# Four modulation blocks moved from the context tiles to the head of layer 1's attention

### Which function is being tuned?

```python
cond = jax.nn.silu(c)
cond_ctx = jax.nn.silu(c_ctx)
h, hc = x, ctx
for l in range(DEPTH):
    need_ctx = l < DEPTH - 1
    sh1, sc1, g1, sh2, sc2, g2 = jnp.split((cond @ w_mod[l] + b_mod[l])[:, None, :], 6, axis=-1)
    sh1c, sc1c, g1c, sh2c, sc2c, g2c = jnp.split(cond_ctx @ w_mod[l] + b_mod[l], 6, axis=-1)
    u = rms_norm(h, norm1_g[l]) * (1.0 + sc1) + sh1
    uc = rms_norm(hc, norm1_g[l]) * (1.0 + sc1c) + sh1c
    y, yc = token_mixers(u, uc, ...)          # neighbourhood, GQA and differential attention, convolution
    h = h + g1 * (y @ w_out[l])
    u = rms_norm(h, norm2_g[l]) * (1.0 + sc2) + sh2
    h = h + g2 * expert_choice_ffn(u, ...)
...
def mha(q, k, v, scale):
    s = jnp.einsum('bqhd,bkhd->bhqk', q, k) * scale
    p = softmax_f32(s).astype(v.dtype)
    return jnp.einsum('bhqk,bkhd->bqhd', p, v)
```

### Which lines change?

Blocks 8 to 11 are computed between the first score products of layer 1's attention, in banks 5 and 6, which the third and fourth turn use later; these turns now wait for the third and fourth block's addition. ScalarE copies these four blocks instead of VectorE. A "pick" inside the attention first pays what is owed, that is, it hands the weights' slot back as soon as the block's products are done. Block 12 stays among the context tiles, at 34.8 instead of 42.3.

```diff
--- before.py
+++ after.py
@@ -426,6 +426,11 @@
             return 2 + m if m < 4 else 6 + m % 2
 
         MOD_LATE = range(8, 13)
+        MOD_FILL = range(8, 12)
+
+        def late_bank(i):
+
+            return 5 + i % 2 if MOD_LATE[i] in MOD_FILL else 2
 
         block = ctx.enter_context(nc.Block())
 
@@ -504,7 +509,7 @@
             def mod_products(m, bank):
 
                 w = ready(at["mod", m])
-                if m in MOD_LATE:
+                if m == MOD_LATE[-1]:
                     pe.wait_ge(sig["mod_ev"], m)
                 elif m >= MOD_R[2]:
                     pe.wait_ge(sig["mod_cp"], m - 1)
@@ -678,7 +683,8 @@
                 steps += [(fill_at(f) + 2.54, "turn", i) for i, f in enumerate(at_l.fills)]
                 steps += [(pair_at(q) + 4.8, "values", q) for q in range(len(at_l.quads))]
                 if l == 0:
-                    steps += [(32.3 + 2.5 * x, "mod", x) for x in range(5)] + [(33.3 + 2.5 * x, "pick", x) for x in range(5)]
+                    steps += [(x - 0.45 - 0.07 * (x == 3), "mod", x) for x in range(4)] + [(34.8, "mod", 4)]
+                    steps += [(x + 0.45 + 0.15 * (x == 3), "pick", x) for x in range(4)] + [(35.8, "pick", 4)]
                 for _, what, i in sorted(steps):
                     if what == "scores":
                         kind, g, where, t = at_l.pairs[i]
@@ -711,6 +717,9 @@
                             owner = at_l.fills[i - 4][2]
                             done = evacuated(at_l, i - 4)
                             pe.wait_ge(s["t_act" if owner == "ACT" else "t_dve"], done[0 if owner == "ACT" else 1])
+
+                        if l == 0 and i in (2, 3):
+                            pe.wait_ge(sig["mod_ev"], MOD_FILL[i] + 1)
 
                         n = len(quad_tiles(at_l, q))
                         blocks_ = range(4 * j, min(4 * j + 4, 2 * n))
@@ -737,9 +746,10 @@
                                                start=x == 0, stop=x == len(ktiles) - 1, tile_position=(0, 64 * e))
                         mm.then_inc(s["o_mm"], 1)
                     elif what == "mod":
-                        mod_products(MOD_LATE[i], 2)
+                        mod_products(MOD_LATE[i], late_bank(i))
                     elif what == "pick":
-                        mod_pick(MOD_LATE[i], 2, MOD_TOK["context"][i % 2])
+                        pay()
+                        mod_pick(MOD_LATE[i], late_bank(i), MOD_TOK["context"][i % 2])
                 pay()
                 pe.wait_ge(s["o_ev"], s0["quads"] + len(at_l.quads))
 
@@ -1143,8 +1153,14 @@
                 steps = [(u // 2 + 1.86 + 0.01 * (u % 2), "exp", u) for u in range(2 * len(at_l.pairs))]
                 steps += [(fill_at(f) + 5.01, "turned", i) for i, f in enumerate(at_l.fills) if f[2] == "ACT"]
                 steps += [(pair_at(q) + 7.61, "out", q) for q in range(len(at_l.quads))]
+                if l == 0:
+                    steps += [(x + 1.865, "mod", x) for x in range(4)]
                 for _, what, i in sorted(steps):
-                    if what == "exp":
+                    if what == "mod":
+                        if i >= 2:
+                            act.wait_ge(sig["mod_pk"], MOD_LATE[i] - 1)
+                        mod_copy(MOD_LATE[i], late_bank(i), MOD_TOK["context"][i % 2])
+                    elif what == "exp":
                         kn = keys(at_l.pairs[i // 2])
                         act.wait_ge(s["s_max"], s0["units"] + i + 1)
                         act.activation(ex[:, i % N_EX, 0:kn], ex[:, i % N_EX, 0:kn], ACT.Exp, scale=-1.0,
@@ -1486,7 +1502,7 @@
                     steps += [(p + 2.31, "inverse", (p, 0))] if kind == "D" else [(p + 1.43 + 0.01 * i, "inverse", (p, i)) for i in range(2)]
                 steps += [(fill_at(f) + 4.76, "turned", i) for i, f in enumerate(at_l.fills) if f[2] == "DVE"]
                 if l == 0:
-                    steps += [(33.6 + 2.5 * x, "mod", x) for x in range(5)] + [(34.6 + 2.5 * x, "pick", x) for x in range(5)]
+                    steps += [(x + 2.07, "pick", x) for x in range(4)] + [(36.1, "mod", 4), (37.1, "pick", 4)]
                 for _, what, i in sorted(steps, key=lambda x: x[0]):
                     if what == "top":
                         p, x = i // 2, i % 2
@@ -1541,9 +1557,9 @@
                         n = P * min(4, 2 * len(quad_tiles(at_l, q)) - 4 * j)
                         dve.tensor_copy(pt[:, q % N_PT, 512 * j:512 * j + n], ps[:, 3 + i % 4, 0:n]).then_inc(s["t_dve"], 1)
                     elif what == "mod":
-                        mod_copy(MOD_LATE[i], 2, MOD_TOK["context"][i % 2])
+                        mod_copy(MOD_LATE[i], late_bank(i), MOD_TOK["context"][i % 2])
                     elif what == "pick":
-                        mod_add(MOD_LATE[i], 2, MOD_LATE[i] // MOD_BLOCKS, MOD_LATE[i] % MOD_BLOCKS)
+                        mod_add(MOD_LATE[i], late_bank(i), MOD_LATE[i] // MOD_BLOCKS, MOD_LATE[i] % MOD_BLOCKS)
 
                 wc = TOK if l == 0 else LAT
                 for i in range(2):
```

### What did one profiled run look like?

How to read it: one execution, slowest core, us unless ns; L and a number is a source line. 1 busy time by engine, 2 the same in 40 slices (tenths; PEclk the granted TensorE clock), 3 DMA queues, 4 the chain that set the end, 5 groups by cost and what they waited for, 6 DMA issues and landing times.

```text
span 2118.0 us, 40681 instructions
## 1 busy us (share of the span) xinstructions
PE 1933.4 (91%) x18156; PEld 1247.9 (59%) x18156; DVE 687.1 (32%) x1329; ACT 507.8 (24%) x1118; POOL 344.1 (16%) x200
## 2 busy tenths in 40 slices
PE   6999989989879999999998899979893999988896
PEld 4656656755557666666665546557642666655553
DVE  3085367762520000000002444367635111111113
ACT  4001246640402111211111311246602111110012
POOL 0004037730000111001110004038600000000000
PEclk9999989999989999999999999989996999999999
DMA  9431110062499999999996321110035999999994
GB/s 397 179 137 40 40 40 2 2 266 92 179 378 420 405 401 409 406 411 402 399 387 255 144 75 40 40 41 1 8 153 220 386 426 427 426 428 427 426 428 183
DMA packets 43738, 525.46 MB, mean 248 GB/s; under 512 B 5232, under 2 KB 5232, under 8 KB 13488
## 3 DMA queue, kind: packets, MB, share of 16 engines
q1 hardware_dynamic: 35136, 492.21, 56.2%
q0 software_dynamic: 6992, 25.43, 3.8%
q10 hardware_dynamic: 1440, 5.24, 0.6%
HBM read 506.88 MB, written 15.99 MB: 247 GB/s over the span
## 4 chain that ended last, share of the span: by engine, by line
PE 69%; DMA 11%; DVE 7%; issue 5%; PEld 3%; POOL 2%; ACT 2%; ACTq 0%; SPq 0%; DVEq 0%; PEldq 0%; POOLq 0%
PE ps L886 14%; PE ps L581 12%; PE ps L880 9%; PE ps L892 7%; PE ps L759 6%; PE ps L702 4%; PE ps L599 4%; DMA ring<-in_w_exp 3%; PE ps L1001 2%; PE ps L720 2%; POOL arena L1740 2%; PE ps L736 2%; DMA u<-in_w_exp 2%; DMA arena<-in_w_exp 2%; DVE arena L1515 2%
## 5 line engine op out<-in xcount | busy, mean ns | idle before, releaser
L581 PE MATMUL ps<-u,ring 128*128 128x512 f32 (+1 forms) x800 | 276.9, 507 | 0.0
L1740 POOL TENSOR_SCALAR arena<-arena,rsum 128x768 f32<-128x768 f32 (+3 forms) x120 | 216.5, 1819 | 291.0 <-DVE rsum L1535 241.1
L581 PEld LDWEIGHTS ps<-u,ring 128*128 128x128 f32 x800 | 151.7, 190 | 123.7 <-issue 115.7
L1664 DVE SCALAR_TENSOR_TENSOR arena<-arena,ps 128x512 f32<-128x512 f32 x40 | 27.4, 685 | 538.3 <-ACT arena L1226 538.3
L886 PE MATMUL ps<-ring,arena 128*32 128x256 f32 x3200 | 184.0, 381 | 6.2 <-PE ps L892 3.9
L880 PE MATMUL ps<-ring,arena 128*64 128x256 f32 x1408 | 161.1, 385 | 16.1 <-DMA ring<-in_w_exp 9.4
L880 PE MATMUL ps<-arena 128*64 128x256 f32 x1344 | 151.1, 380 | 13.8 <-DMA arena<-in_w_exp 10.9
L1150 ACT ACTIVATE arena<-arena,negmax 128x768 f32<-128x768 f32 (+3 forms) x160 | 129.8, 812 | 112.2 <-DVE arena L1515 91.4
L886 PEld LDWEIGHTS ps<-ring,arena 128*32 128x32 f32 x3200 | 117.5, 110 | 64.2 <-issue 13.4
L880 PEld LDWEIGHTS ps<-ring,arena 128*64 128x64 f32 x1408 | 105.0, 139 | 70.2 <-DMA ring<-in_w_exp 16.1
L702 PE MATMUL ps<-arena 64*128 64x256 f32 (+4 forms) x576 | 118.2, 518 | 26.9 <-DVE arena L1515 15.5
(11 more groups left out here) (203 smaller groups left out, 2281.5 us busy)
## 6 DMA issues: line engine op xcount, KB each, us to landing
ring<-in_w_exp SPq DMA_DIRECT2D x94, 2048.0 KB
arena<-in_w_exp SPq DMA_DIRECT2D x78, 2048.0 KB, 28.2
ring<-in_w_mod SPq DMA_DIRECT2D x20, 2048.0 KB
u<-in_w_exp SPq DMA_DIRECT2D x20, 2048.0 KB, 28.0
ring<-in_w_in SPq DMA_DIRECT2D x10, 2048.0 KB
ring<-in_w_out SPq DMA_DIRECT2D x4, 2048.0 KB
arena<-in_w_mod SPq DMA_DIRECT2D x4, 2048.0 KB, 11.9
u_rows<-arena ACTq DMA_DIRECT2D x10, 512.0 KB, 2.9
```

What stands on the lines that cost most here:

```text
L581: mm = pe.matmul(ps[:, bb, 0:n], w[:, k, P * ct:P * ct + P], u[:, k, t0:t0 + n], start=k == 0, stop=k == KD - 1)
L1740: pool.tensor_scalar(e0, e0, rsum[:, c0:c0 + 1], None, ALU.mult).then_inc(s["p_norm"], 1)
```

### How fast was the old version?

| | |
|---|---|
| median of 3 runs | 2120.46 us |
| lowest, highest | 2116.8, 2122.64 us |
| profiled execution: its time, span in the trace | 2119.77, 2118.0 us |
| TensorE busy (products) | 1933.4 us, 91% |
| VectorE, ScalarE, GpSimd busy | 687.1, 507.8, 344.1 us |
| mean granted TensorE clock | 0.972 of full speed |
| moved by DMA | 525.46 MB, mean 248 GB/s |

### What did the forecast say?

TensorE was taken as the limit among the context tiles (19.07 of 20 us busy). +1 us at the head and -7.5 later were summed to -6.5 us, giving 2113.5 us, range 2109 to 2119.5.

### What happened to the run time?

About level: a run takes 0.25% less time than it did.

The kernel after the change took 2115.48 us, median of 20 runs (2111.31 to 2120.17), against 2120.41 us (2116.8 to 2124.99, 20 runs) before: 4.9 us less, ratio 0.9975 with a 95% interval of 0.9967 to 0.9983. The forecast was 2113.5 us, in a range of 2109 to 2119.5. The profiled execution took 2112.36 us, with a mean granted clock of 0.975 (before 0.972).

A forecast was written before the change was run, and what follows sets the result against it.

The forecast's parts named there:

- +1 us at the head: Head of layer 1's attention: net loss of 1 us, the fifth score group starting at about 304 against 303.23.
- The term of the context tiles: Context tiles: four blocks take 9.6 us off TensorE; three quarters, 7.5 us, shorten the run as waits open up.
- The first fall of the clock: Attention head: half speed ahead of the first moved block, about 3.8 us in a 2.1 us gap; full by 291.
- the blocks in the gaps keep the clock up: Attention head: TensorE nearly always busy, so full speed returns by about 291, not 303; a pair costs 3.9 us, not 4.9.
- The wait for the fourth block: Attention head: transposes waiting for the fourth block's last addition lose another 1 us.
- dense work later hides some: After the head: dense work hides some of the 1 us the transposes lose; no size given.
- The strongest other side: Attention head: clock stays at half, fifth group some 13 us later, time near 2127; slower overall given 0.09.
- no block waited for its weights: Attention head: third block's weights land before 290, the fourth's follow the first block's slot; no wait for a load.

The follow-up runs named there:

- the wait filled: Changed kernel plus three unread 512-column products into bank 7 between the fourth pick and fourth turn; 2114.70 us (12 runs), ratio 0.9972.

### Why was the prediction right in its direction and wrong in some of its terms?

**The main cause.** The change takes 4.9 us off (6.0 and 7.4 us in two later comparisons) because four modulation blocks (each the products of the conditioning vector with 512 columns of weights) leave the context tiles, the last third of the pairs in layer 1's attention, where TensorE was busy 44.55 of 50.67 us. That stretch became 6.3 us shorter, in each of three traces of the changed kernel alike (44.37 to 44.39 us). With the same blocks left out of the old kernel altogether it became 7.3 us shorter, and the run took 2113.05 us against 2121.46. The head of the attention, where the blocks go, changes the time by +4.4, -1.4 and +0.1 us in those three traces (from the score products of the first pair, its score group, to those of the seventh, against 26.81 us before); what differs between the three is the course of the clock. Together the attention is 1.9, 7.8 and 6.3 us shorter in the three, 5.3 on average.

**Luck in the sum.** The forecast had +1 us at the head, and the three traces average +1.0. That is luck: the forecast took this from a fall of the clock ahead of the blocks that two of the three traces don't have, and the loss that they show comes from a later fall that it did not have at all.

**The term of the context tiles: right mechanism, mis-sized.** Forecast was that of 9.6 us of TensorE's time three quarters would come back, 7.5 us (7.2 would be three quarters; and its sum of -6.5 us leads from 2120.5 to 2114.0 and not to 2113.5); it was 6.3. TensorE's busy time fell by 8.8 us there, not 9.6. The forecast added up rounded durations of single groups, and neighbouring groups overlap by some 0.06 us each; that is only a part of the difference, and the rest stays open. And TensorE's idle time rose from 6.1 to 8.6 us: score products wait for VectorE's reduction (0.3 us before, 1.4 after), turns for GpSimd's normalizing (1.4 before, 2.5 after).

**The first fall of the clock: wrong as a fixed event.** The forecast took from one trace that the clock falls ahead of the first moved block, which would run at half speed for 3.8 us, with full speed back by 291. In the three traces of the changed kernel that block took 2.81, 1.93 and 1.93 us: in two of them the clock did not fall there at all. In the traces of its three variants (the fourth block in bank 7, the wait filled, the wait longer) the first block took 2.40, 1.93 and 3.17 us. That the blocks in the gaps keep the clock up was right: the second score group took 1.56 us in all three, where it took 2.93 before, and the fifth group started 18.1, 16.8 and 16.8 us behind the first, against 18.8 before and 19.5 forecast.

**The wait for the fourth block: right in size, a fall of the clock behind it missed.** One microsecond was forecast for the transposes (the fourth turn) that wait for the fourth block's addition, with part of it hidden by later work. TensorE's wait is 1.46 or 1.47 us in all three traces, because VectorE takes the fifth pair's reductions before the addition. Where the clock stayed full the wait cost 1.1 us: that trace takes 8.61 us from the fifth score group to the seventh, and with the fourth block in bank 7, without the wait, it is 7.50 us. The missing term is a fall of the clock behind the wait: the same stretch took 13.07 us in one trace with a fall and 10.17 in another. With the wait taken away, by putting the fourth block into bank 7, the one trace shows no fall there and the kernel took 2112.45 us, 3.0 under the changed kernel on the same chip. With the wait at 2.91 us instead of 1.47 its one trace shows a fall, and it took 2119.08 us, 5.6 over the changed kernel beside it and not to be told from the old one (ratio 0.9992, 0.9982 to 1.0002). With the wait as the change makes it, three traces show a long fall, none, and a short one.

These runs fit a fall that comes with the wait, but they don't show that the wait is the whole cause. The old kernel's TensorE waits 1.31 us between the fifth and the sixth score group as well (1.40 with the blocks left out of it), and the clock stays full in both traces. What the blocks and loads ahead of the wait add was not tested apart from it. By the Trainium skill (TensorE: Matmul & The Clock Gate, Part 1), recent activity decides the clock, and the monitor runs freely instead of starting with the kernel. The traces agree with that as far as they go: one program with one wait of 1.47 us met three courses of the clock.

**Later work hides nothing of a loss at the head.** From the seventh to the 33rd score group every one of the traces takes 101.5 to 101.6 us, whether the head came early or late. In the first trace the lag of 4.12 us at the seventh group is still 4.11 at the 33rd. The forecast's "dense work later hides some" was wrong from there on; of the wait's 1.47 us, some 0.4 were absorbed before the seventh group, where TensorE without this wait waits 0.46 us for VectorE.

**The strongest other side**, a head at half speed throughout and a time near 2127 us, did not come: no trace of the changed kernel has it. And no block waited for its weights, as forecast: the fourth block's products start at 298.99, right behind the third pick.

**What one trace would have misled about.** The trace of the old kernel and the first one of the changed kernel differ by 7.4 us in their span, but only 2.2 us of that are there when the attention ends. The rest arises behind it, in code that the change doesn't touch, and that part took 1649 to 1657 us over eight traces of all kernels, without order by kernel. It begins with products that wait 1.33 us in every trace and then last 2.82 us in five traces and 4.50 or 4.51 us, at half speed, in the other three. Head and rest vary by themselves by as much as the change is worth; the medians and the parts of the trace say more than two spans.

**What stays open.** What decides whether the clock falls at a wait of 1.3 to 1.5 us is not shown. In what share of the executions the clock falls at the wait was not measured: there are three traces of the changed kernel. That 3.0 us are won by taking the wait away rests on 7 and 12 runs whose ratios' intervals overlap (0.9948 to 0.9974, and 0.9965 to 0.9992). Whether the same is won by putting the fourth block's addition ahead of the fifth pair's reductions on VectorE was not tried.

### What carries over to other kernels?

Work moved from a stretch where an engine is nearly always busy into its gaps elsewhere need not win all of its time (here 6.3 of 8.8 us), as the waits that it covered come to light. When it borrows a buffer in the gap, look at who uses that buffer next, and at what stands ahead of the step that frees it: a wait of 1.5 us on TensorE came with 4.5 us more where the clock fell for long, so a buffer whose next use is later is worth a try (bank 7 here, 3.0 us less by the medians, with intervals that overlap). And treat a fall of the clock in one trace as something that may happen, not as a step of the sum.

### What did the runs show of the hardware that was not expected?

- The granted clock differs between executions of the same program at the same place: behind a wait of 1.47 us it was 0.67 and then 0.50 in one trace, 1.00 and 1.00 in another, 0.92 and 0.65 in a third (4 us stretches from 304 to 312 us).
- A wait of 1.46 or 1.47 us was followed by a fall to half speed in two traces of three, after some 18 us in which TensorE had no gap longer than 0.2 us; waits of 1.31 and 1.40 us at nearly the same place in two traces without the blocks there were not.
- Behind the attention one wait of 1.33 us, the same in eight traces, was followed by products at full speed in five (2.82 us) and at half speed in three (4.50 or 4.51 us).
- Three products of 512 columns in float32 took 2.82 us (six records); the trace of the old kernel has 1.02 us for one of them ahead of the attention, so this could have been read beforehand.
